# Routed rows turned back by 256-column products, two raw units held behind the gathers, and a re-ordered last residual

**Profile.** One profiled execution on the slowest core, in us unless ns is written; L12 is line 12 of the kernel. 1 busy time (PEld: TensorE's weight loads), 2 busy tenths in 40 slices (PEclk: granted clock), 3 DMA queues, 4 the chain that ended last, 5 costly groups with the idle time before them and its releaser, 6 DMA issues.

```text
span 1739.1 us, 24104 instructions
## 1 busy us (share of the span) xinstructions
PE 1598.3 (92%) x9625; PEld 1376.5 (79%) x9626; DVE 759.3 (44%) x1111; ACT 648.3 (37%) x877; POOL 458.3 (26%) x359
## 2 busy tenths in 40 slices
PE   6999899999999999999799989999789999999991
PEld 3998668779999999999599866886667888787781
DVE  2206664251222222222620666517478545845743
ACT  4411444261111111111441145525267444745632
POOL 1330235335333333333433023522310110211003
PEclk9999999999999999999999989999689999999996
DMA  9320674205222222222022045311589765876914
GB/s 363 129 75 13 221 264 171 73 25 182 73 72 75 75 78 78 78 74 72 24 94 83 19 166 181 122 49 49 206 310 323 239 221 191 322 249 195 331 43 146
DMA packets 41990, 250.20 MB, mean 144 GB/s; under 512 B 4992, under 2 KB 7168, under 8 KB 15904
## 3 DMA queue, kind: packets, MB, share of 16 engines
q1 hardware_dynamic: 34912, 224.57, 35.9%
q0 software_dynamic: 6256, 21.56, 4.6%
q10 hardware_dynamic: 720, 2.62, 0.4%
HBM read 229.33 MB, written 19.46 MB: 143 GB/s over the span
## 4 chain that ended last, share of the span: by engine, by line
PE 78%; DVE 10%; DMA 3%; ACT 3%; issue 3%; POOL 2%; SPq 0%; POOLq 0%; DVEq 0%; ACTq 0%
PE ps L407 28%; PE ps L829 13%; PE ps L726 8%; PE ps L847 6%; PE ps L693 5%; DVE wl L1949 3%; PE ps L522 3%; PE ps L555 2%; DVE smn L1666 2%; PE ps L566 2%; DVE probs L1682 1%; DMA raw<-stream 1%; PE ps L420 1%; PE ps L642 1%; POOL rstd L1103 1%
## 5 line engine op out<-in xcount | busy, mean ns | idle before, releaser
L1076 POOL TENSOR_TENSOR wl<-raw,wh 128x2048 fp32r<-128x2048 f32 x55 | 254.2, 4632 | 482.1 <-ACT wh L1261 482.1
L829 PE MATMUL ps<-wh,xg 128*128 128x512 f32 x768 | 250.7, 398 | 9.7 <-issue 5.4
L407 PE MATMUL ps<-hn_h,wh 128*128 128x320 f32 x1088 | 250.6, 311 | 9.4 <-ACTq L1462 8.4
L407 PE MATMUL ps<-hn_l,wh 128*128 128x320 f32 x1088 | 247.8, 309 | 0.0
L407 PE MATMUL ps<-hn_h,wl 128*128 128x320 f32 x1088 | 247.8, 309 | 0.0
L407 PEld LDWEIGHTS ps<-hn_h,wh 128*128 128x128 f32 x1088 | 181.2, 188 | 13.0 <-ACTq L1462 11.0
L407 PEld LDWEIGHTS ps<-hn_l,wh 128*128 128x128 f32 x1088 | 182.0, 188 | 0.0
L407 PEld LDWEIGHTS ps<-hn_h,wl 128*128 128x128 f32 x1088 | 181.9, 188 | 0.0
L829 PEld LDWEIGHTS ps<-wh,xg 128*128 128x128 f32 x768 | 146.4, 191 | 42.1 <-issue 6.9
L829 PE MATMUL ps<-wl,xg 128*128 128x512 f32 x384 | 151.3, 394 | 0.0
L1261 ACT CAST wh<-raw 128x2048 fp32r<-128x2048 f32 x59 | 111.1, 1904 | 82.2 <-PE ps L407 47.0
(11 more groups left out here) (270 smaller groups left out, 2957.2 us busy)
## 6 DMA issues: line engine op xcount, KB each, us to landing
raw<-stream SPq DMA_DIRECT2D x155, 1024.0 KB, 4.9
raw_x<-stream SPq DMA_DIRECT2D x48, 1024.0 KB, 7.1
sum_d<-zero POOLq DMA_DIRECT2D x7, 512.0 KB, 5.8
x<-x SPq DMA_DIRECT2D x5, 512.0 KB, 10.2
hn_d<-hrow ACTq DMA_DIRECT2D x5, 512.0 KB, 3.0
eacc<-sum_d SPq DMA_DIRECT2D x5, 512.0 KB, 6.0
y<-x SPq DMA_DIRECT2D x5, 512.0 KB, 2.6
hn_d<-zero POOLq DMA_DIRECT2D x2, 512.0 KB, 10.2
```

What stands on the lines that cost most here:

```text
L407: last = mm(o, w_of(hi[sl], k), xp[:, k, xc[0]:xc[1]], start=(k == 0 and hi is wh and xp is hn_h), stop=(k == KC - 1 and hi is wl))
L829: last = mm(bank(b + st, 0, 512), xg[h][:, kk, part, st * 128:(st + 1) * 128], w[:, k * 512:(k + 1) * 512], start=(kk == 0 and i == 0), st ...
L1076: nc.gpsimd.tensor_tensor(wl[s][:, :], raw[s][:, :], wh[s][:, :].bitcast(F32), ALU.subtract).then_inc(wl_ready, 1)
```

**Old kernel.**

| what | value |
|---|---|
| time, median of 3 runs | 1742.0 us (1741.21 to 1742.64) |
| profiled execution, its own time | 1740.93 us |
| its span | 1739.1 us |
| PE busy | 1598.3 us, 92% |
| DVE busy | 759.3 us, 44% |
| ACT busy | 648.3 us, 37% |
| POOL busy | 458.3 us, 26% |
| HBM | 143 GB/s over the span |
| experts' first product (L829) / last product (L847) | 1253.9 us / 1703.1 us from the span's start |

**Reference program.**

```python
def moe_ffn(x, w_router, e_gate, e_up, e_down):
    logits = jnp.einsum('btd,de->bte', x, w_router, preferred_element_type=jnp.float32)
    top_v, top_i = lax.top_k(logits, TOP_K)
    w = jax.nn.softmax(top_v, axis=-1)
    gates = jnp.sum(jax.nn.one_hot(top_i, N_EXPERTS, dtype=jnp.float32) * w[..., None], axis=-2)
    out = jnp.zeros(x.shape, jnp.float32)
    for e in range(N_EXPERTS):
        out = out + gates[..., e:e + 1] * swiglu(x, e_gate[e], e_up[e], e_down[e]).astype(jnp.float32)
    return out.astype(x.dtype)
...
    hn = rms_norm(x, P['g_ffn_pre'][l]) * (1 + sc_f) + sh_f
...
        ff = moe_ffn(hn, P['w_router'][i], P['e_gate'][i], P['e_up'][i], P['e_down'][i])
    x = x + gt_f * rms_norm(ff, P['g_ffn_post'][l])
```

**Patch.**

`turn_back` now multiplies each 128-column block of channels by a matrix of 256 columns, an identity beside a block of zeros, and sums two neighbouring blocks in one accumulation; the number of products is the same. The raw units 4 and, behind it in the queue, 5 of the first turn wait until the rows of the second expert have been gathered, where unit 4 waited for the last turned-back tile. In the last turn ScalarE no longer waits for both token tiles before it copies results, and `add_rows` waits and adds by token tile. At the end the roots are taken in two batches, of two tiles and of three, and the residual multiplies by the gate row before the root is there, then scales and adds in one instruction.

```diff
--- before.py
+++ after.py
@@ -195,6 +195,7 @@
         hrow = at("hrow", [128, NT, D], F32, m_off)
         xrow = [at(f"xrow{h}", [128, 2, D], F32, m_off + (20480, 0)[h]) for h in range(2)]
         yrow = at("yrow", [128, 2, D], F32, m_off + 8192)
+        egated = at("egated", [128, NT, D], F32, m_off + 20480)
         ehid_h = at("ehid_h", [128, 2, SLOTS], F32R, m_off + 16384)
         ehid_l = at("ehid_l", [128, 2, SLOTS], F32R, m_off + 18432)
         esg = at("esg", [128, 2, SLOTS], F32, m_off + 28672)
@@ -221,7 +222,7 @@
         sel4 = consts[:, NCONST - 2:NCONST]
         tok_c = consts[:, NCONST - 4 - NT:NCONST - 4]
         spare_c = consts[:, NCONST - 4:NCONST - 2]
-        ident_r = at("ident_r", [128, 128], F32R, top[0])
+        ident_w = at("ident_w", [128, 3 * 128], F32R, top[0])
         dft_h = sb("dft_h", [128, 2 * 128], F32R)
         dft_l = sb("dft_l", [128, 2 * 128], F32R)
         ones = sb("ones", [128, 128])
@@ -766,8 +767,11 @@
                     b = 2 + 2 * (t % 3)
                     fill(("ht", t), b)
                     for c in range(KC):
-                        mm(bank(b, c * 128, (c + 1) * 128), hn_h[:, c, t * 128:(t + 1) * 128], ident_r[:, :], start=True, stop=False)
-                        last = mm(bank(b, c * 128, (c + 1) * 128), hn_l[:, c, t * 128:(t + 1) * 128], ident_r[:, :], start=False, stop=True)
+                        odd = c % 2
+                        to = bank(b, (c - odd) * 128, (c - odd + 2) * 128)
+                        at_c = ident_w[:, (1 - odd) * 128:(3 - odd) * 128]
+                        mm(to, hn_h[:, c, t * 128:(t + 1) * 128], at_c, start=not odd, stop=False)
+                        last = mm(to, hn_l[:, c, t * 128:(t + 1) * 128], at_c, start=False, stop=bool(odd))
                     last.then_inc(bank_full[b], 1)
 
 
@@ -979,7 +983,7 @@
                 elif j == 3:
                     full(sp, ("turn", 3, KC - 1))
                 elif j == 4:
-                    full(sp, ("ht", NT - 1))
+                    sp.wait_ge(rows_here[1], 32)
                 elif j == 5:
                     full(sp, ("list", 1))
                     sp.wait_ge(added, ADDED_0)
@@ -1096,11 +1100,11 @@
             def rsqrt(l, kind, width, no, count=1, eps=EPS):
 
                 c = stat_col(l, kind, no)
-                pool.wait_ge(ssq_ready, stat_no(l, kind, no))
+                pool.wait_ge(ssq_ready, stat_no(l, kind, no) + count - 1)
                 nc.gpsimd.tensor_scalar(msq[:, c:c + count], ssq[:, c:c + count], 1.0 / width, eps, ALU.mult, ALU.add).then_inc(pool_step, 1)
                 steps[0] += 1
                 pool.wait_ge(pool_step, steps[0])
-                nc.gpsimd.tensor_tensor(rstd[:, c:c + count], msq[:, c:c + count], mhalf[:, 0:count], ALU.pow).then_inc(rstd_ready, 1)
+                nc.gpsimd.tensor_tensor(rstd[:, c:c + count], msq[:, c:c + count], mhalf[:, 0:count], ALU.pow).then_inc(rstd_ready, count)
 
             def half_sums(l):
 
@@ -1150,9 +1154,9 @@
 
             def add_rows(rows, nth):
 
-                pool.wait_ge(yrow_ready, nth)
-                pool.nop().then_inc(pool_mark, 1)
                 for st in range(2):
+                    pool.wait_ge(yrow_ready, nth - 2 + 2 * st)
+                    pool.nop().then_inc(pool_mark, 1)
                     nc.gpsimd.indirect_dma_start(out=sum_d, out_offset=bass.IndirectOffsetOnAxis(ap=rows[:, st:st + 1], axis=0),
                                                  in_=yrow[:, st, :], in_offset=None, compute_op=ALU.add).then_inc(added, 16)
 
@@ -1244,8 +1248,8 @@
                 if l + 1 < L:
                     two_norms((l, "post_f"), (l + 1, "pre_a"))
                 else:
-                    for t in range(NT):
-                        rsqrt(l, "post_f", D, t)
+                    rsqrt(l, "post_f", D, 0, 2)
+                    rsqrt(l, "post_f", D, 2, 3)
 
         @block.scalar
         def _(act):
@@ -1478,7 +1482,9 @@
                 act.wait_ge(landed_x[j % RAWS], landed_0[j % RAWS] + 16 * (j // RAWS + 1) + (h + p * 2) * (16 * N_EU // RAWS))
                 nc.scalar.copy(wh_x[j % SPLITS][:, :], raw_x[j % RAWS][:, :]).then_inc(wh_ready, 1)
 
-            nc.scalar.copy(ident_r[:, :], ident).then_inc(ident_r_ready, 1)
+            nc.scalar.activation(ident_w[:, 0:128], ident, ACT.Copy, scale=0.0)
+            nc.scalar.activation(ident_w[:, 256:384], ident, ACT.Copy, scale=0.0)
+            nc.scalar.copy(ident_w[:, 128:256], ident).then_inc(ident_r_ready, 1)
             for t in range(NT):
                 full(act, ("ht", t))
                 b = fills.named["ht", t][0]
@@ -1535,9 +1541,9 @@
                 if isinstance(p, int) and p + h == 0:
                     act.wait_ge(tab_landed, 16)
                 nc.scalar.copy(gslot[:, :], tab[:, two(p * 4 + 2 * h), 1]).then_inc(gslot_taken, 1)
-                turned_by(act, (named(p), h, "y", 0, 1), p)
-                turned_by(act, (named(p), h, "y", 1, 1), p)
                 if more:
+                    turned_by(act, (named(p), h, "y", 0, 1), p)
+                    turned_by(act, (named(p), h, "y", 1, 1), p)
                     exp_split(N_EU + 2, p, h)
                 act.wait_ge(gslot_taken, 1 + h + p * 2)
                 act.wait_ge(added, ADDED_0 + h * 32 + p * 64)
@@ -1777,15 +1783,22 @@
 
             def residual(l, kind, t):
 
-                r = 2 * l + (kind == "post_f")
-                y = eacc if (l, kind) == (1, "post_f") else acc
                 dve.wait_ge(rstd_ready, stat_no(l, kind, t))
                 c = stat_col(l, kind, t)
-                link(v.scalar_tensor_tensor(out=y[:, t, :], in0=y[:, t, :], scalar=rstd[:, c:c + 1],
+                link(v.scalar_tensor_tensor(out=acc[:, t, :], in0=acc[:, t, :], scalar=rstd[:, c:c + 1],
                                             in1=gate_bc[:, 0 if t < 4 else 1, :], op0=ALU.mult, op1=ALU.mult))
-                if r == 3:
+                v.tensor_tensor(x[:, t, :], x[:, t, :], acc[:, t, :], ALU.add).then_inc(x_ready, 1)
+
+            def last_residual():
+
+                for t in range(NT):
                     dve.wait_ge(sum_here[t], 16)
-                v.tensor_tensor(x[:, t, :], x[:, t, :], y[:, t, :], ALU.add).then_inc(x_ready, 1)
+                    link(v.tensor_tensor(egated[:, t, :], eacc[:, t, :], gate_bc[:, 0 if t < 4 else 1, :], ALU.mult))
+                for t in range(NT):
+                    dve.wait_ge(rstd_ready, stat_no(1, "post_f", t))
+                    c = stat_col(1, "post_f", t)
+                    v.scalar_tensor_tensor(out=x[:, t, :], in0=egated[:, t, :], scalar=rstd[:, c:c + 1], in1=x[:, t, :],
+                                           op0=ALU.mult, op1=ALU.add).then_inc(x_ready, 1)
 
             def mixed_residual(l):
 
@@ -2093,8 +2106,7 @@
                 if l == 1:
                     route()
                     experts()
-                    for t in range(NT):
-                        residual(1, "post_f", t)
+                    last_residual()
                     break
                 gate_rows(1)
                 nb = N_BLK
```

**Forecast.** It took one chain to bound the front: last rows stored, gathered, turned and multiplied, with VectorE limiting the gain. Front 7 us plus tail 5.5 us gave 12.5 us off 1742.0, so 1729.5 us, range 1725.5 to 1735.

**After the run.** New time over old: 0.9891, so faster.

The changed kernel takes 1722.87 us, the median of 3 runs (1719.13 to 1724.17), against 1742.0 us: a ratio of 0.9891, with a 95% interval of 0.9851 to 0.9931. The profiled execution took 1719.13 us, with a span of 1717.3 us.

What follows compares the result with a forecast made beforehand.

Steps and rivals of the forecast that it cites:

- The wider products buy nothing: Turning back rows: as many products as before, 283 ns for 256 columns against 272 for 128 at full clock; no gain.
- VectorE limits the front's gain to 7 us: Ahead of the first expert product: VectorE's splits and gate copies limit the gain from store and gather to 7 us.
- Store and gather: Layer 1 routing, last rows: store lands in about 3 us instead of 8.59, 5.6 saved; gather of 8.68 saves 1.5 to 2.5.
- Nothing given back: First turn's weights: the held units are needed only some 15 us later, so the hold costs nothing.
- the strongest way to a slower kernel: Held units starve the first turn: two units waited for in full cost 14 us, ending at 1743.5 us; chance of slower 0.02.
- The end: Behind the last product: second add 3.6 us sooner, last sums 2.5 us, stores give back 0.5 to 1; about 5.5 us.

**Why the forecast was too small.**

**The main cause.** The change made the kernel 19.1 us faster (1742.0 to 1722.87 us) where 12.5 were forecast (1729.5 us, range 1725.5 to 1735): 7 ahead of the first expert product and 5.5 behind the last. The profiles gained 15.4 us ahead of the first expert product and 6.0 us behind the last, so it is the front that was put too low. Its gain comes from two parts, and neither gives all of it alone. Under products of 256 columns TensorE kept its full clock while rows were turned back: 12.8 us from the first such product to the end of the last, where it took 18.1. With two weight units held, the last store landed in at most 3.0 us instead of 8.59, and the gather behind it ran without weight units beside it. With the hold alone, the time from the first turned-back product to the first expert product fell from 46.4 to 37.1 us; with the wide products alone to 38.7; with both to 31.0. The two gains taken singly, 9.3 and 7.7 us, add up to more than the 15.4 of both, so they save in part the same wait.

**"The wider products buy nothing": this step failed.** It set 283 ns for 256 columns against 272 for 128 and took both at the full clock. But the row that gave the 272 as its minimum also gave a median of 415, which meant that most narrow products had not run at the full clock. The granted clock of the stretch, 0.52, was not read. The wide product is indeed no faster at the same clock (120 ns from one to the next, against 111); its worth is that the clock does not fall. In the four profiles with narrow products (the kernel before, the hold alone, the new end alone, and the whole change without the wide products) the clock fell to 0.50 while such products ran back to back; in the two with wide products it stayed at 1.00. The mean clock of whole executions, which also counts falls elsewhere, points the same way: the six executions of the whole change without the wide products lie between 0.962 and 0.972, all below the three of the changed kernel (0.977 to 0.982), and 25 executions of the kernel before average 0.965 against 0.970 in 12 of that kernel with wide products. So a fall by chance is unlikely as an account. The Trainium skill ("TensorE: Matmul & The Clock Gate", section "What's actually happening") says that the clock has two states and that the gate between them goes by how busy the engine has recently been. The traces agree that there are two levels, 0.50 and 1.00; but the profile's busy share, 12.5 of 12.5 us under the lower one, does not tell which of them is granted.

**"VectorE limits the front's gain to 7 us": right as a limit, mis-sized and not fixed.** VectorE's splits and gate copies do set the first expert product once the rows come early. With the hold alone that product followed the copies by 2.3 us, as it does in the changed kernel. In the profile before the copies end at 1242.1 us, so that the product would come at 1244.4 instead of 1253.9: 9.5 us, not 7, and 9.3 were measured with the hold alone. And the limit itself moved. VectorE makes the second expert's list from a product that TensorE runs behind the last turned-back rows, and the splits and gate copies come after that list. With the clock up the list's product ended at 1221.7 instead of 1227.6, and the gate copies at 1236.5 instead of 1242.1. These 5.6 us are most of the 6.1 (37.1 less 31.0) that the wide products add on top of the hold. The forecast held this limit fixed because it held the turning back fixed. Undoing only the wide products lengthened this stretch from 31.0 to 37.8 us and moved the median from 1722.9 to 1728.4 us; those two times by themselves don't differ beyond their intervals.

**Store and gather: right in kind, the gather too small.** The store was put at 3 us and took at most 3.0. From the first gather's start to the turning of its rows took 11.3 us before and 6.5 after, 4.8 saved where 1.5 to 2.5 was forecast of the landing alone: the second gather's rows came 3.6 us sooner after its start (5.1 where it was 8.7), and it started 1.2 us sooner behind the first. The hold stops all units behind the two as well: SyncE's queue issued none from 1203 to 1235 us, where the kernel before issued two beside the last store. The Trainium skill ("DMA: Bandwidth & Descriptors", section "Queues, rings and completion order") says that each DMA engine goes round the queues that have work, a packet at a time; the traces agree that the queues share the engines, as the last store from ScalarE's queue took 8.3 to 8.7 us beside weight units from SyncE's, in the three kernels that fetch them there, and 2.6 to 3.1 without them. That the turns go packet by packet is shown by no run here.

**Nothing given back: right in sum.** The held units did not starve the first turn, the strongest way to a slower kernel: the experts' products took 448.4 us from first to last after the change and 449.1 before. The single profiles of the other kernels lie between 444 and 452 us there, so a microsecond or two can't be read from this. About one was given back by another way: TensorE now stood idle for the 5.1 us ahead of the first expert product, its clock fell to 0.50 and stayed there up to about 1244 us, and the first 36 expert products took 11.0 us where they took 10.1 before, and 8.4 at 1.00 with the wide products alone.

**The end: right.** 5.5 us were forecast and 6.0 measured: the second add 3.6 us sooner, as forecast, the last sum 3.2 us sooner after the last square, and 0.8 given back, half between the second add and the last square and half by the closer stores. With the new end alone the distance from the last product to the end was 29.7 us, against 36.0.

**What stays open.** Why the clock holds under the wide products stays open: they are wider and also sum four products in one accumulation where the narrow ones sum two, and no run separates the two. The profiled execution gained 21.8 us and the median 19.1, mostly since the other two executions of the changed kernel took 3.7 and 5.0 us more than the profiled one. They have no trace of their own; their mean clock was lower (0.977 and 0.978, against 0.982). The falls of the clock ahead of the change that differ from one execution to the next were seen, but not traced to a cause.

**What to carry to other kernels.**

Before an operation is priced, read the granted clock of its own stretch, not the mean of the span or the minimum of its row: a median far above the minimum (415 against 272 ns here) was the sign that most of these products ran at the lower level. An operation that costs the same at a given clock can still be worth several microseconds if the engine keeps its clock through it. And when a limit is taken from another engine, follow that engine's work back to what starts it: here it hung on the very products whose cost was said not to matter.

**What the hardware showed that was not expected.**

TensorE's granted clock fell from 1.00 to 0.50 under products of 128 columns issued back to back, each behind a weight load of its own, in all four profiles with such products; before the change the engine was shown busy for all of the 12.5 us around and behind the fall. It stayed at 1.00 under as many products of 256 columns in both profiles with those. At the full clock the two followed each other at 111 and 120 ns, so that twice the columns cost 8% more time.
